# Two chained transformer blocks on one core: third layer's attention begun on idle banks, step sizes between the value pairs, output sums one residual later

## The diff under test

The four value units become two stages of two, `vra` and `vrb`, with `dt` between them; ACT's Silu of a convolved unit is put behind the next unit's rounding; DVE takes dt out after the first four value products and the rotation. In `out0` the streamed sums stand behind residuals 1, 3 and 4, and PE has one more dummy matmul. In layer three, scores 2 and 3 use banks 5 and 4; ACT loads its Exp table behind query unit 9 and rounds the third output unit inside attention; PE does part of output units 1 and 0 ahead of and behind the last value step.

```
@@ weight_phases @@
     out.append(Phase("in1", 24, KD * P))
+    out.append(Phase("vra", 2, KD * P, 2, 2))
     out.append(Phase("dt", 1, KD * 16))
-    out.append(Phase("vr", 4, KD * P, 2, 2))
+    out.append(Phase("vrb", 2, KD * P, 2, 2))
@@ banks of scores @@
         def score_bank(a):
+            if a in (2, 3):
+                return bank[7 - a]
             return (bank[6], bank[7], bank[0], bank[1])[a % 4]
@@ PE: out0 @@
                 def with_mlstm():
+                    idle(bank[3], 3 * P)
                     for k in order[4:]:
@@ PE: attention and the output behind it @@
+            def out_ahead():
+                f = ph["out2"]
+                def some(u, k0, k1):
+                    w_h, w_l = (part_slot(x, f, u, KD) for x in (w_hi, w_lo))
+                    for k in range(k0, k1):
+                        last = two_halves(bank_of(f.first_taken + u), w_h[:, k], w_l[:, k], h_both[:, :, k, late],
+                                          k == 0, k == KD - 1)
+                    return last
+                def before_values():
+                    pe.wait_ge(s["att_e"], 2 * AH + 2 * LH)
+                    pe.wait_ge(s["split"], 2 * (f.first_unit + 2))
+                    pe.wait_ge(s["att_y"], AH // 2 + 4)
+                    some(1, 0, 4)
+                def after_values():
+                    pe.wait_ge(s["att_y"], AH // 2 + KD - 1)
+                    some(1, 4, KD - 1)
+                    pe.wait_ge(s["att_pt"], 2 * AH + 2 * LH)
+                    some(0, 0, KD - 1)
+                    pe.wait_ge(s["att_y"], AH // 2 + KD)
+                    some(0, KD - 1, KD).then_inc(s["steps"], 1)
+                    some(1, KD - 1, KD).then_inc(s["steps"], 1)
+                    pe.wait_ge(s["split"], 2 * (f.first_unit + BANKS))
+                    some(2, 0, KD).then_inc(s["steps"], 1)
+                return before_values, after_values
...
-                    if a == 2:
+                    if a == 4:
                         pe.wait_ge(s["taken"], ph["out2"].first_taken)
...
+                before_values()
                 values(heads // 2 - 1)
...
             linear("in1", 0, TOK, gate=next_h(), after=spread_last, early=True)
+            token_linear("vra")
             linear("dt", 0, TOK, M=16)
-            token_linear("vr", after=ssd_prepare)
+            ssd_prepare(0)
+            token_linear("vrb")
+            ssd_prepare(1)
...
-            pe.wait_ge(s["att_y"], AH // 2 + LH // 2)
-            linear("out2", L0, L1)
+            out_after()
+            linear("out2", L0, L1, first=BANKS)
@@ ACT: how far ahead units are rounded @@
-                    if name == "vr" and u + 2 >= f.units:
+                    if name == "vrb":
                         ahead = f.units - u
+                    if name == "uq" and u + 1 == f.units:
+                        ahead = SLOTS - 1
@@ ACT: inside attention, per two tiles @@
                     for n in (a + 4, a + 5):
                         if n < 2 * heads:
                             exps(n)
+                    if a == 8:
+                        round_next()
@@ ACT: in1, vra, dt, vrb @@
-                if u >= 16:
-                    act.wait_ge(s["taken"], ph["in1"].first_taken + u + 1)
-                    act.activation(t1[:, u, :], conv1[:, u % 2, :], ACT.Silu).then_inc(s["conv_act"], 1)
+                if u > 16:
+                    silu_conv(u - 1)
+            def silu_conv(u):
+                act.wait_ge(s["taken"], ph["in1"].first_taken + u + 1)
+                act.activation(t1[:, u, :], conv1[:, u % 2, :], ACT.Silu).then_inc(s["conv_act"], 1)
...
+            silu_conv(23)
+            phase("vra")
+            for i in range(TT):
+                keep_xs(i)
             phase("dt")
...
-            phase("vr", ssd_prepare)
+            phase("vrb")
@@ ACT: query unit u taken out @@
+                if u == 9:
+                    act.activation(token_std[:, 2:3], ones[:, 0:1], ACT.Exp)
@@ DVE: residuals @@
+                behind_k = {1: 0, 3: 2, 4: 4} if name == "out0" else {k: k for k in range(KD - 1)}
...
-                    if k < KD - 1:
-                        carried(f, units * k)
+                    if k in behind_k:
+                        carried(f, units * behind_k[k])
@@ DVE: layer two @@
-                each_product("dt", lambda p, b: copy(dt_rows[0:16, :], b[0:16, :]))
-                taken("vr")
+                taken("vra")
...
                 last.then_inc(s["rope_ready"], 1)
+                each_product("dt", lambda p, b: copy(dt_rows[0:16, :], b[0:16, :]))
```

More of the change, by code:

```diff
@@ L123, in steps_after @@
     def steps_after(self, u):
-        if self.name in ("va_gates", "vma", "vmb", "vr"):
+        if self.name in ("va_gates", "vma", "vmb", "vra", "vrb"):
             u = u // 2 * 2 + 1
@@ L1249, in ssd_prepare @@
                         last.then_inc(s["sd_t"], 1)
-                    pe.wait_ge(s["taken"], ph["vr"].first_taken)
+                    pe.wait_ge(s["taken"], ph["vrb"].first_taken)
                     for i in range(TT):
@@ L1735, in keep_xs @@
                 act.activation(xt[:, i, :], bank[5 + i % 2][:, :], ACT.Copy).then_inc(s["sd_tt"], 1)
+            phase("vra")
+            for i in range(TT):
+                keep_xs(i)
             phase("dt")
-            def ssd_prepare(u):
-                if u == 0:
-                    for i in range(TT):
-                        keep_xs(i)
-                if u == 1:
-                    softplus_part(3, dtmp)
-                    act.wait_ge(s["dt_ready"], 1)
-                    act.activation(log_dt, log_dt, ACT.Ln).then_inc(s["dt_log"], 1)
-                    act.activation(token_m[:, 0, 7:8], ones[:, 0:1], ACT.Exp)
-            phase("vr", ssd_prepare)
+            softplus_part(3, dtmp)
+            act.wait_ge(s["dt_ready"], 1)
+            act.activation(log_dt, log_dt, ACT.Ln).then_inc(s["dt_log"], 1)
+            act.activation(token_m[:, 0, 7:8], ones[:, 0:1], ACT.Exp)
+            phase("vrb")
             act.wait_ge(s["log_ready"], 1)
@@ L3102, in _layout @@
     arrays["in1"] = _units(np.concatenate([q1, k1, g1, z1, xbc1], 1), P)
-    arrays["vr"] = _units(v1, P)
+    arrays["vra"], arrays["vrb"] = _units(v1[:, :2 * P], P), _units(v1[:, 2 * P:], P)
     arrays["dt"] = _units(dt1, 16)
```

13 lines of the change are left out of this document (7 added, 6 removed).

## The computation

```
q, k, v, g, z, xbc, dt_raw = split(h @ w_in)                 # layer two
xbc = silu(depthwise_conv_centred(xbc, conv_w, conv_b))
xs, bm, cm = split(xbc)
dt = softplus(dt_raw + dt_bias)                              # the step sizes
log_a = dt * (-exp(a_log))
...
q = (rms_norm(c_q, q_norm_w) @ w_uq).reshape(b, l, 16, 96)   # layer three
s = einsum('bqhd,bkhd->bhqk', q, k) * 96 ** -0.5
p = softmax(s)
o = einsum('bhqk,bkhd->bqhd', p, v)
out_l = o.reshape(b, L, 16 * 64) @ w_out
h_lat = h_lat + m_lat[2] * out_l                             # the residual
```

## Where the time went without the edit

| | |
|---|---|
| median of 3 runs | 1475.01 us (1473.5 to 1480.08) |
| profiled execution | 1476.13 us |
| its span | 1474.3 us |
| mean granted clock of PE | 0.992 |
| busy PE, DVE, ACT, POOL | 96%, 58%, 45%, 57% of the span |
| DMA | 242.53 MB, 164 GB/s over the span |

### Its profile

How to read it: one execution, slowest core, us unless ns; L and a number is a source line. 1 busy time by engine, 2 the same in 40 slices (tenths; PEclk the granted TensorE clock), 3 DMA queues, 4 the chain that set the end, 5 groups by cost and what they waited for, 6 DMA issues and landing times.

```text
span 1474.3 us, 21723 instructions
## 1 busy us (share of the span) xinstructions
PE 1414.6 (96%) x8322; PEld 1178.0 (80%) x8322; DVE 848.4 (58%) x1639; ACT 659.7 (45%) x1069; POOL 837.7 (57%) x670
## 2 busy tenths in 40 slices
PE   5999989999999999999999999999999999999997
PEld 2977889999988887546878888888888955888886
DVE  3798677776666687588675334321136568554522
ACT  3455765555543233684342222322236376545442
POOL 1533417998965443585444455444436620699996
PEclk9999999999999999999999999999999989999999
DMA  9657606776775652010445555533333420365664
GB/s 368 253 181 288 228 24 223 247 264 238 246 249 200 197 177 84 31 44 12 174 172 195 189 188 199 198 106 96 101 93 122 117 77 1 117 194 181 189 194 127
DMA packets 71319, 242.53 MB, mean 164 GB/s; under 512 B 7473, under 2 KB 13105, under 8 KB 70833
## 3 DMA queue, kind: packets, MB, share of 16 engines
q1 hardware_dynamic: 68800, 237.15, 48.0%
q10 hardware_dynamic: 2416, 4.00, 0.9%
HBM read 239.02 MB, written 1.05 MB: 163 GB/s over the span
## 4 chain that ended last, share of the span: by engine, by line
PE 44%; POOL 5%; DVE 4%; DMA 2%; ACT 2%; issue 1%; DVEq 0%; ACTq 0%
PE bank L567 10%; PE bank L568 10%; PE bank L569 10%; POOL w_lo L1906 5%; PE bank L576 4%; PE bank L577 2%; DMA raw<-in_up 1%; PE bank L1038 1%; PE cond_a L1038 1%; ACT w_hi L1375 1%; DVE h_both L2125 1%; PE cond_a L1098 1%; PE bank L1046 1%; PE bank L1058 1%; PE cond_b L1058 1%
## 5 line engine op out<-in xcount | busy, mean ns | idle before, releaser
L1906 POOL TENSOR_TENSOR w_lo<-raw,w_hi 128x512 fp32r<-128x512 f32 (+1 forms) x612 | 777.5, 1299 | 599.7 <-ACT w_hi L1375 589.9
L1375 ACT ACTIVATE w_hi<-raw 128x1024 fp32r<-128x1024 f32 (+3 forms) x301 | 308.8, 1029 | 586.7 <-PE bank L569 409.6
L567 PE MATMUL bank<-h_both,w_hi 128*128 128x512 f32 (+1 forms) x1208 | 414.0, 343 | 6.9 <-DVE h_both L2125 1.7
L569 PE MATMUL bank<-h_both,w_lo 128*128 128x512 f32 (+1 forms) x1208 | 410.4, 340 | 0.0
L568 PE MATMUL bank<-h_both,w_hi 128*128 128x512 f32 (+1 forms) x1208 | 410.3, 340 | 0.0
L567 PEld LDWEIGHTS bank<-h_both,w_hi 128*128 128x128 f32 x1208 | 227.0, 188 | 41.0 <-DVE h_both L2125 5.0
L569 PEld LDWEIGHTS bank<-h_both,w_lo 128*128 128x128 f32 x1208 | 227.0, 188 | 26.6
L568 PEld LDWEIGHTS bank<-h_both,w_hi 128*128 128x128 f32 x1208 | 227.1, 188 | 25.4
L2010 DVE CUSTOM_DVE_ANT_0 ada_junk<-ada_w,cond_a 128x1024 bf16<-128x1024 f32 x128 | 153.5, 1215 | 13.1 <-DVE work L2572 7.4
L1992 DVE TENSOR_TENSOR hidden_both<-work,hidden_both 128x256 fp32r<-128x256 f32 (+1 forms) x66 | 56.6, 858 | 141.4 <-ACT hidden_both L1450 141.4
L567 PE MATMUL bank<-hidden_both,w_hi 128*128 128x256 f32 (+1 forms) x374 | 124.3, 332 | 0.7 <-POOL w_lo L1906 0.7
(11 more groups left out here) (450 smaller groups left out, 2201.1 us busy)
## 6 DMA issues: line engine op xcount, KB each, us to landing
raw<-in_up SPq DMA_DIRECT2D x132, 512.0 KB, 3.5
ada_w<-in_ada SPq DMA_DIRECT2D x128, 512.0 KB, 4.5
raw<-in_down SPq DMA_DIRECT2D x48, 448.0 KB, 3.5
raw<-in_out SPq DMA_DIRECT2D x24, 512.0 KB, 3.7
raw<-in_down SPq DMA_DIRECT2D x24, 512.0 KB, 3.6
raw<-in_in SPq DMA_DIRECT2D x24, 512.0 KB, 3.8
arena<-in_ada SPq DMA_DIRECT2D x16, 512.0 KB, 11.7
raw<-in_uq SPq DMA_DIRECT2D x12, 384.0 KB, 3.1
```

The source lines that it names most:

```text
L567: pe.matmul(out, w_h, x_h, start=first, stop=False)
L569: return pe.matmul(out, w_l, x_h, start=False, stop=last)
L1375: act.activation(part_slot(w_hi, f, u), raw_slot(f, u), ACT.Copy).then_inc(s["rounded"], 1)
L1906: pool.tensor_tensor(part_slot(w_lo, f, u)[:, a:b], raw_slot(f, u)[:, a:b], part_slot(w_hi, f, u)[:, a:b].bitcast(F32), ALU.subtract).then ...
```

## Measured

New time over old: 0.9944, so faster.

The changed kernel takes 1465.65 us (median of 15 runs, 1462.59 to 1469.81), the kernel before 1473.5 in as many (the first three of them gave the 1475.01 above). The ratio is 0.9944, with a 95% interval of 0.9931 to 0.9957. By it the changed kernel takes 8.3 us less, between 6.3 and 10.2; the two medians are 7.85 apart. The forecast was 1466, range 1461 to 1471.5.

A forecast was written before the change was run, and what follows sets the result against it. PE, busy 96% of the span, was taken as the bound. Value pairs 2.05 to 3.5, first output 0 and attention 7.4 made 10.9 us at full clock; less 1.5 for one fall, 9.4, hence 1466, range 1461 to 1471.5.

The forecast's parts named there:

- Value pairs: Layer two's value products and step sizes: 2.05 us of waits removed net, up to 3.5 if the half clock goes.
- The new wait for DVE's convolution: Before the first pair's third value product, PE waits 0.95 us for the bank that DVE's last convolution leaves.
- upper end, 3.5: At the value pairs: 2.05 us of waits plus 1.46 if the second pair's half clock goes.
- Attention's start: Layer three: turn 0 (first transposes of probabilities) 4.0 us earlier, 2.2 more from there to first values at full clock.
- a further 2.2: From turn 0 to the first values in layer three's attention: 2.2 us more gained if the clock stays up.
- Attention's end and the deferred rounding: Waits before last values and output filled, 1.73 us gained; third output unit's rounding inside attention costs 0.5.
- First output: Sums moved behind later residuals: unit 4 gains 0.3 us at most; net 0, bounds -0.3 and +0.3.
- one fall left over: One half-clock fall of 3.4 us remains, most likely at the second value pair: 1.5 us off the gain.
- Rival 1: Clock stays full at value pairs and attention's start: 10.9 us gained, 1464.6; chance 0.24.
- Rival 2: Clock falls at both places, at attention's start about as long as before: 7.2 us gained, 1468.4; chance 0.16.
- Rival 3: Turn 0 hangs on ACT's last copy, so 1.1 us instead of 4.0 there: 4.3 gained, 1471.2; chance 0.12.
- Rival 4: Slower: clock falls before turn 0 and stays low in attention, up to 1491 us; chance 0.04.

The follow-up runs named there:

- end: Kernel before with only attention's end changed (output units 0 to 2 begun around the last values): 1473.06 us, ratio 0.9989.
- l2: Kernel before with only the layer-two part (value units in two pairs, step sizes between, Silu one unit later): 1470.51 us, ratio 0.9976.
- before: The kernel without the change: median 1474.57 us over 69 runs; its profiled execution took 1476.13.
- banks: Kernel before with only scores 2 and 3 on banks 5 and 4, ACT's order as before: 1472.14 us, ratio 0.9986.
- act: Kernel before with only ACT's moves (Exp table behind query unit 9, third output unit rounded inside attention): 1473.27 us, ratio 0.9995.
- start: Kernel before with both parts of attention's start (scores 2 and 3 on new banks, ACT's moves), without the end's part: 1469.27 us, ratio 0.9970.
- out0: Kernel before with only the first output's part (sums behind residuals 1, 3 and 4, one more dummy matmul): 1473.52 us, ratio 0.9992.
- after: The changed kernel with all parts of the change: 1465.65 us, ratio 0.9944 to the kernel before.
- fill: Changed kernel with two dummy matmuls of 384 columns in PE's wait before turn 0: 1466.02 us, ratio 0.9936.
- fill2: Changed kernel with dummy matmuls in three waits, one before turn 0 and two in the state-space scan: 1465.98 us, ratio 0.9937.
- nobanks: Changed kernel with scores 2 and 3 back on banks 0 and 1, waiting again for ACT's last query copy: 1466.86 us, ratio 0.9946.

## Afterwards

### Why the prediction was right, and where one term was not

- **Value pairs: right, term by term.** 2.05 of waits were forecast. By the profiles the stretch up to the transposes is 0.56 shorter (140.80 to 140.24 from `in1` on) and the second pair at full clock 1.54 (16.65 in end, 15.11 in l2): 2.1. The new wait for DVE's convolution stood where it was expected; the prediction's own numbers make it 0.91 (570.06 less 569.15), not 0.95, and it was 0.71. What I could not tell, the clock, shows in the counts: with the old order five of six profiles (before, banks, act, start, out0; not end) have half clock in the second pair, 1.3 to 2.6 us each beyond end's 16.65; with the new order none of seven. Three of these seven (after, fill, fill2) have a fall 3.5 us behind the pair instead, which costs 0.2 there. So the upper end, 3.5, is what came in the profiles.
- **Attention's start: mechanism right, the term mis-sized.** "4.0 gained" at turn 0 took the wait of 2.00 and the slow scores of the earlier trace rows for the kernel's own. In the three other profiles with this start turn 0 stands at 6.3 to 6.9, so the wait part is 1.0 to 1.6. The rest was half clock on scores 2 and 3 and a DMA later than in the other profiles. I had counted the clock as a further 2.2 from turn 0 on; in that execution half clock ran from 1187.7 to 1197.9, so scores 2 and 3 had it too. (And of the 10.45 us from turn 0 to the first values 4.8 were at half clock, not most.) The mean of the four profiles with the old start is 17.3 us from first score to first values, of the six with the whole new one 13.8 (13.5 five times): 3.5 in place of the forecast 6.2, or 2.7 without the profile of before.
- **Attention's end and the deferred rounding: the sum right, by luck.** 1.73 - 0.5 was forecast, 1.2 measured as the mean of six profiles. The rounding itself cost 0.15 of the 0.5. DVE's wait at the sums behind the output took 0.39, a wait that the prediction did not have ("so nothing waits").
- **First output: right.** 0.3 gained at unit 4, as much or more lost behind the output, and no change of time that 12 runs could show.
- **The sum.** 9.4 was forecast, 8.9 is the difference of the two profiled executions, 8.3 goes by the ratio. At equal clock the four parts give 1.9 + 2.2 + 1.2 + 0.4 = 5.7 ± 2.2, the whole change 5.6 ± 0.9: they add up, within wide bounds. (By the plain ratios the parts give 10.8 ± 4.4 against 8.3.) The rise of the mean clock from 0.9921 to 0.9950 is 2.9 times 1.06, 3.1 us more. The profiles make the sum 3.6 at the pairs, 3.5 at attention's start and 1.2 at its end: 8.3. That 9.4 came so near is luck: attention's start was 2.7 too high, and against that stand the 1.5 that I took off for one fall left over. That 1466 came nearer still is luck too: the 1475.01 that I started from lay 1.5 above the 1473.5 of fifteen runs, and the gain was as much too high.
- **The rivals.** Rival 1, full clock at both places, is what most profiles show; its time, 1464.6, is below the median because of the mis-sized term. Rival 2, a fall at both, stands in no profile with the new order. In the changed kernel's own profile one fall is left, as forecast, but at attention's start, not at the second pair. Rival 3 is out: ACT's last copy ends 2.9 us before turn 0. Rival 4 is out: no profile has a longer half-clock stretch in attention than before.

Left open: why the clock falls at some waits and not at others. That the removed waits brought them at the pairs and at attention's start is argued from counts, not shown: nobanks, which puts one of these waits back, has no fall there, and where fill and fill2 fill waits only one of the other profiles with the new banks has a fall to compare with. Falls in the mLSTM (near 169 us) come with the kernel's code there unchanged, in eight of thirteen profiles. Falls behind the first output (near 234) come in two of the six profiles without that part of the change and in five of the seven with it, where the sums wait longer; no experiment addressed them.

### What to carry to other kernels

Look at the clock of a stretch before you price a wait in it: one profiled execution may hold a half-clock stretch that others don't, and the wait then looks twice its size; a second profile of nearly the same kernel tells. Two edits that move one instruction earlier by different ways overlap, so price them together, from what ends last when both are in. And a small wait on a busy engine may be worth more than its length where the clock falls behind it, but only in a stretch that this engine bounds.

### What the runs showed that I had not expected

- About a third of the gain goes with the clock: 3.1 of 8.7 us by the fit, at mean granted clocks of 0.9921 and 0.9950. The fit shows that they go together; that the waits bring the falls rests on the counts at the pairs (5 of 6, 0 of 7) and at attention's start (5 of 6, 1 of 7), each from one profile of a kernel.
- What half clock costs depends on where in the scan it falls. Against one stretch at 668, where DVE is busy nearly throughout (122.3 us for the whole scan), the profiles have 0.2 more with one at 602, 1.3 more with one at 685, where DVE is idle, 1.7 more with two at 660 and 674, and 2.9 more with a third at 611.
- Four low halves on POOL beside DVE's rotation took 6.97 us where four without took 5.03, and the rotation's instructions 1.99 and 1.92 where one alone took 1.22.
